# A new opening for layer 0: B loaded in long rows, modulation summed on TensorE, pooling by banded matrices

## The chip, the cores and the metric

One core of a Trainium2 chip runs the whole program. The metric is device time in microseconds (us) for one run of the program; lower is better. The engines are TensorE (PE, with PEld for its weight loads), VectorE (DVE), ScalarE (ACT), GpSimd (POOL) and SyncE (SP), which here only issues DMAs. The queues of SP, ACT and POOL issue DMAs in program order, so a wait in one holds back everything behind it.

## The reference, cut to what matters

A trunk of two layers over 512 tokens of 1024 channels. Only the first half of layer 0 is touched:

```python
def _modulate(x, c, g, w, b):            # adaLN
    m = (c @ w + b)[:, None, :]          # w: 1024 x 3072, one conditioning vector c
    shift, scale, gate = jnp.split(m, 3, axis=-1)
    return _rmsnorm(x, g) * (1.0 + scale) + shift, 1.0 + gate

def _ab_mixer(h, w_in, w_out, ...):
    proj = h @ w_in                      # 1024 -> 512 (ua) + 512 (ub)
    ya = _pool_mixer(ua, pool_w, pool_scale)
    yb = _s5_mixer(ub, ...)
    return jnp.concatenate([ya, yb], axis=-1) @ w_out
```

`_pool_mixer` takes four groups of 128 channels: of group g it takes the mean over the last 2, 4, 8 or 16 tokens (fewer at the start) minus the token itself, times a 128x128 matrix, times a scale. `_s5_mixer` is a diagonal complex state space model, 32 groups of 16 channels with 64 states each, then GELU and a sigmoid gate (GLU). Layer 0 goes on with a squared-ReLU MLP, layer 1 with two attention mixers and another MLP.

## The kernel before, in words

x is held transposed as xT: 8 tiles of 128 channels by 512 tokens. Weights come in slots of 1 MB (1024 x 256) through two buffers. `prep(n)` on ScalarE rounds a slot to w_hi, `prep(n)` on VectorE makes the remainder w_lo (L1151), and a product is three TensorE matmuls: hi by hi, lo by hi, hi by lo (L1502 is the helper that records nearly every product, L1506 that of transposes). A tile of output is 24 matmuls of 512 columns. Slots 0 and 1 (AB_IN) give ub, slots 2 and 3 give ua, slot 4 is GLU, slots 5 to 8 are AB_OUT.

**adaLN.** The four vectors m are c @ w. A row e is a load of 128 x 768 of w (384 KB); eight rows make a unit, four units a modulation. Units 0 to 2 are shift and scale of the first modulation; without them no projection starts. Rows 0 to 7 are multiplied on TensorE (`ada_early`: the six 128x128 blocks of a row are the weights, one column of c is the moving operand), rows 8 to 63 on VectorE (`ada_steps`, L981 and L984) and then summed over partitions (`ada_sums`). Rows 0 to 23 have a ring of 10 buffers, the others a ring of 3. SyncE issues the rows among the slots and waits whenever a ring is full.

**S5.** From lambda and dt VectorE computes powers (pw_re, pw_im, pw_ni), then B times a factor (bz, bd), then F (six operations on 128x2048). GpSimd computes G from C and the powers (six operations on 128x2304, L578 and L586). TensorE transposes F into E (e_re, e_im) and multiplies bd with G into kr, which 16 DMAs copy into the Toeplitz matrices toep. ub goes through DRAM (u_scratch) into runs of 8 tokens (u_run). Then come injections (E by u_run), on VectorE a scan over 64 runs (`chain`, in two halves), and on TensorE the Toeplitz products and the state outputs of both halves. y goes through DRAM into y_t, then GELU and GLU; cat_f (L1287) is the gated result and the last input of AB_OUT.

**Pooling.** GpSimd adds shifted copies of ua (L602 to L611), and TensorE multiplies by pool_w.

**Order on TensorE:** small transposes, C, 4 rows, transposes of x with sums of squares, 4 rows, E, unit sums, kr, slots 0 to 2, injections, slot 3, Toeplitz, state outputs of half 0, sum of unit 3, half 1, sum of unit 4, pooling, GLU, AB_OUT.

## Time and profile before

| | |
|---|---|
| time, median of 3 runs | 1409.36 us (1405.4 to 1412.83) |
| profiled execution, its own time | 1407.79 us |
| its span, first to last instruction | 1406.0 us |
| TensorE busy | 1301.4 us, 93% |
| VectorE, ScalarE, GpSimd busy | 58%, 33%, 11% |
| first projection product, first product of the first MLP | at 108.35 us, at 297.35 us |
| mean granted clock of TensorE | 0.954 |

Times count from the start of the span. The end of a matmul is modelled, so the distance from one record's start to the next tells its price better than its duration. A float32 product that isn't split into hi and lo has two records. The granted clock is the share of 2.4 GHz that the throttle let through: 1.00 is 2.4 GHz, 0.50 is 1.2 GHz.

### The profile page before, as it was taken

How to read it: one execution, taken by the hardware profiler on the slowest of the kernel's cores; microseconds unless marked ns; L12 is line 12 of the kernel's file. 1: busy time of each engine (PE TensorE's matmuls, PEld its weight loads, DVE VectorE, ACT ScalarE, POOL GpSimd, SP SyncE). 2: the span in 40 equal slices, each digit the busy share in tenths (PEclk: the TensorE clock that was granted, in tenths of full speed). 3: DMA queues.
4: the chain of work that ended last, by engine and by line, in shares of the span. 5: the costliest groups of instructions: out<-in, count | busy, mean ns of one | idle time of the engine just before them, and what ended most of it. 6: DMA issues, size and time to landing. Idle time of an engine off the chain costs nothing.

```text
span 1406.0 us, 16180 instructions
## 1 busy us (share of the span) xinstructions
PE 1301.4 (93%) x6140; PEld 1046.0 (74%) x6140; DVE 813.8 (58%) x1132; ACT 458.8 (33%) x605; POOL 157.7 (11%) x172
## 2 busy tenths in 40 slices
PE   4549788899999999999999998999999999999999
PEld 4347686788888888888778895555778888888887
DVE  2989787766555465565446895765364343343432
ACT  1223213233132141221343226777143132241321
POOL 1700440310000000015000000111310000000022
PEclk9768858999999999999999998999999999999999
DMA  8235745735544444442212230000213332223321
GB/s 255 69 97 157 180 131 180 253 120 180 165 163 170 160 157 157 157 157 76 91 60 90 90 101 19 0 1 0 82 53 106 98 105 96 89 89 93 101 74 60
DMA packets 136912, 157.68 MB, mean 112 GB/s; under 512 B 24168, under 2 KB 117536, under 8 KB 136864
## 3 DMA queue, kind: packets, MB, share of 16 engines
q1 hardware_dynamic: 121808, 151.72, 33.2%
q10 hardware_dynamic: 14480, 3.74, 1.4%
q0 software_dynamic: 576, 1.57, 0.3%
q8 instruction: 30, 0.49, 0.1%
q14 instruction: 18, 0.15, 0.0%
HBM read 151.65 MB, written 4.19 MB: 111 GB/s over the span
## 4 chain that ended last, share of the span: by engine, by line
PE 77%; DVE 12%; DMA 4%; ACT 3%; ACTq 2%; issue 1%; POOL 0%; DVEq 0%; SPq 0%
PE psum L1502 76%; DMA ada_ring<-in_ada_w 3%; DVE w_lo L1151 1%; DVE ada_acc L984 1%; ACTq L690 1%; DVE work L1168 1%; DVE bz L955 1%; PE psum L1506 1%; DVE h_lo L1180 1%; DVE work L955 1%; ACT w_hi L704 1%; ACT z_sb L895 1%; DVE s_t L955 1%; DMA u_scratch<-ub 0%; DVE bd L1125 0%
## 5 line engine op out<-in xcount | busy, mean ns | idle before, releaser
L1502 PE MATMUL psum<-h_hi,w_hi 128*128 128x512 f32 x880 | 346.7, 394 | 16.1 <-DVE w_lo L1151 8.0
L1502 PE MATMUL psum<-h_lo,w_hi 128*128 128x512 f32 x880 | 344.2, 391 | 0.0
L1502 PE MATMUL psum<-h_hi,w_lo 128*128 128x512 f32 x880 | 344.0, 391 | 0.0
L704 ACT ACTIVATE w_hi<-w_raw 128x2048 fp32r<-128x2048 f32 x92 | 174.8, 1900 | 354.6 <-PE psum L1502 316.9
L1151 DVE TENSOR_TENSOR w_lo<-w_raw,w_hi 128x2048 fp32r<-128x2048 f32 x92 | 213.8, 2324 | 108.7 <-ACT w_hi L704 108.3
L1502 PEld LDWEIGHTS psum<-h_hi,w_hi 128*128 128x128 f32 x880 | 165.5, 188 | 56.8 <-issue 13.8
L1502 PE MATMUL psum<-a_hi,w_hi 128*128 128x512 f32 x512 | 202.4, 395 | 0.0
L1502 PE MATMUL psum<-a_hi,w_lo 128*128 128x512 f32 x512 | 202.2, 395 | 0.0
L1502 PE MATMUL psum<-a_lo,w_hi 128*128 128x512 f32 x512 | 202.1, 395 | 0.0
L1502 PEld LDWEIGHTS psum<-h_hi,w_lo 128*128 128x128 f32 x880 | 165.4, 188 | 35.9
L1502 PEld LDWEIGHTS psum<-h_lo,w_hi 128*128 128x128 f32 x880 | 165.6, 188 | 34.8
L1299 DVE SCALAR_TENSOR_TENSOR xT<-psum,mods,xT 128x512 f32<-128x512 f32 x80 | 59.2, 749 | 193.3 <-PE psum L1502 193.2
L1344 DVE TENSOR_TENSOR work<-work 128x512 f32<-128x512 f32 x64 | 44.2, 691 | 127.4 <-ACT work L837 126.6
L1502 PEld LDWEIGHTS psum<-a_hi,w_lo 128*128 128x128 f32 x512 | 96.3, 188 | 23.0
L1502 PEld LDWEIGHTS psum<-a_hi,w_hi 128*128 128x128 f32 x512 | 96.3, 188 | 22.7
L1502 PEld LDWEIGHTS psum<-a_lo,w_hi 128*128 128x128 f32 x512 | 96.3, 188 | 22.7
L837 ACT ACTIVATE work<-psum 128x512 f32<-128x512 f32 x64 | 38.2, 598 | 212.3 <-PE psum L1502 212.3
L559 POOL TENSOR_TENSOR sumsq<-xT 128x512 f32<-128x512 f32 x4 | 4.2, 1042 | 724.7 <-DVE xT L1299 724.7
L1334 DVE SCALAR_TENSOR_TENSOR ada_acc<-ada_l_ring,pb,ada_acc 128x768 f32<-128x768 f32 x56 | 60.0, 1072 | 1.1
L1348 DVE TENSOR_TENSOR a_lo<-work,a_hi 128x512 fp32r<-128x512 f32 x64 | 44.3, 693 | 2.5
L563 POOL TENSOR_TENSOR sumsq<-sumsq,work 128x512 f32<-128x512 f32 x24 | 43.5, 1814 | 1.9
L984 DVE SCALAR_TENSOR_TENSOR ada_acc<-ada_ring,pb,ada_acc 128x768 f32<-128x768 f32 x28 | 32.6, 1165 | 18.6 <-DMA ada_ring<-in_ada_w 17.2
(281 smaller groups left out, 1503.6 us busy)
## 6 DMA issues: line engine op xcount, KB each, us to landing
w_raw<-in_mlp_w SPq DMA_DIRECT2D x64, 1024.0 KB, 5.4
ada_l_ring<-in_ada_w SPq DMA_DIRECT2D x64, 384.0 KB, 6.3
ada_ring<-in_ada_w SPq DMA_DIRECT2D x40, 384.0 KB, 4.6
w_raw<-in_cd_w_in SPq DMA_DIRECT2D x14, 1024.0 KB, 5.2
ada_first<-in_ada_w SPq DMA_DIRECT2D x24, 384.0 KB, 3.7
w_raw<-in_ab_w_in SPq DMA_DIRECT2D x4, 1024.0 KB, 7.0
w_raw<-in_ab_w_out SPq DMA_DIRECT2D x4, 1024.0 KB, 7.2
w_raw<-in_cd_w_out SPq DMA_DIRECT2D x4, 1024.0 KB, 5.1
```

The source lines that it names most:

```text
L563: ins = pool.tensor_tensor(sumsq[:, :], sumsq[:, :], work[3][:, 0:L], ALU.add)
L690: act.dma_start(bb[ri][:, :, :], src[0].rearrange("(t g) p c -> (g p) t c", g=2)).then_inc(b_in, 16)
L704: act.activation(w_hi[n % 2][:, :, 0:w], raw[n % 2][:, :, 0:w], ACT.Copy).then_inc(hi_ready, 1)
L837: act.activation(work[t % 2][:, 0:L], bank[(t0 + t) % 4], ACT.Relu)\
L955: own(dve.tensor_tensor(o, a, b, op))
L984: ins = dve.scalar_tensor_tensor(out=acc[:, :], in0=buf[:, at_, :], scalar=pb[:, k:k + 1], in1=acc[:, :], op0=ALU.mult, op1=ALU.add)
L1151: dve.tensor_tensor(w_lo[n % 2][:, :, 0:w], raw[n % 2][:, :, 0:w], w_hi[n % 2][:, :, 0:w].bitcast(F32), SB).then_inc(lo_ready, 1)
L1299: dve.scalar_tensor_tensor(out=xT[:, k, :], in0=bank[t % 4], scalar=mods[:, a, 16 + k:17 + k], in1=xT[:, k, :], op0=M, op1=A).then_inc(dve ...
L1334: ins = dve.scalar_tensor_tensor(out=ada_acc[:, :], in0=src, scalar=pb[:, k:k + 1], in1=ada_acc[:, :], op0=M, op1=A)
L1344: dve.tensor_tensor(work[2][:, 0:L], work[t % 2][:, 0:L], work[t % 2][:, 0:L], M)\
L1348: dve.tensor_tensor(a_lo[:, t, :], work[2][:, 0:L], a_hi[:, t, :].bitcast(F32), SB)\
L1502: return nc.tensor.matmul(o, lhsT, rhs, start=start, stop=stop, **kw)
```

## The change

- B: instead of two loads in pieces of 64 bytes, two loads into 16 partitions of 8 KB each (raw_bn) and 32 TensorE transposes, read by VectorE from PSUM. The loads of C, pool_w and the skip vector are issued later, behind ScalarE's work on x.
- First modulation: rows 0 to 23 all on TensorE (`ada_early`), with 11 buffers. 1/rms is made from x_nat on ScalarE (four squares with sums) and spread by four products (`spread`), instead of eight products with squares.
- Units 3 and 4: on TensorE too (`ada_unit`), unit 3 ahead of the Toeplitz products, unit 4 between the halves of the state outputs. Their ring of 3 shares memory with the powers, cb, bd and skip_d, so SyncE waits for the last copy of kr (mats_out 12) before it issues row 24.
- G: on VectorE, in ten operations, behind the rotation tables, instead of on GpSimd.
- Pooling: ua by pool_w, by tokens (16 products), then four banded matrices that GpSimd builds; GpSimd's adding is gone.
- Order on TensorE: small transposes, B, x, 20 rows, spread, 4 rows, C, slots 0 and 1, E, slots 2 and 3, injections, pooling, kr, unit 3, Toeplitz, half 0, unit 4, half 1, GLU, AB_OUT. ScalarE issues the 16 toep DMAs instead of SyncE.

Its core:

```diff
-ADA_FIRST = 10
+ADA_FIRST = 11
...
-    ADA_PE = 8
+    ADA_PE = 8 * 5
...
-        more_ada(2)
         sp.dma_start(x_nat[:, :, :], x[0].rearrange("(t p) d -> p t d", p=P)).then_inc(x_in, 16)
-        more_ada(12)
+        more_ada(16)
         load(0, slots[0])
-        more_ada(ADA_EARLY - 14)
+        more_ada(ADA_EARLY - 16)
         load(1, slots[1])
-        load(2, slots[2])
...
-        for m in range(RUN):
-            for g2 in range(2):
-                sp.dma_start(
-                    toep[m * C:(m + 1) * C, :, :].rearrange("c (t g) n -> c g t n", g=2)[
-                        :, g2, :, (RUN - 1 - m) * C:],
-                    kr[g2 * C:(g2 + 1) * C, :, 0:(m + 1) * C]).then_inc(toep_in, 16)
-        load(3, slots[3])
-        more_ada(ADA_RING)
-        more_ada(8 - ADA_RING)
-        load(GLU, slots[GLU])
-        load(AB_OUT, slots[AB_OUT])
-        more_ada(16)
+        for n in range(2, AB_OUT + 1):
+            load(n, slots[n])
+        sp.wait_ge(mats_out, 12)
+        more_ada(22)
         load(AB_OUT + 1, slots[AB_OUT + 1])
-        more_ada(4)
+        more_ada(6)
         load(AB_OUT + 2, slots[AB_OUT + 2])
...
+        pool.wait_ge(h_ready, 8)
+        pool.wait_ge(recip_ready, 1)
+        for g in range(4):
+            win = WINDOWS[g]
+            own(pool.memset(band(g), 1.0 / win))
+            own(pool.memset(first_band(g), 1.0 / win))
+            settle()
+            own(pool.tensor_copy(first_band(g)[:, 0:win], recip[:, 0:win]))
+            settle()
+            for t, w in ((band(g), BAND), (first_band(g), PAD)):
+                own(pool.affine_select(out=t, in_=t, compare_op=ALU.is_ge, fill=0.0, base=0,
+                                       pattern=[[1, w]], channel_multiplier=-1))
+            settle()
+            for t, w in ((band(g), BAND), (first_band(g), PAD)):
+                own(pool.affine_select(out=t, in_=t, compare_op=ALU.is_ge, fill=0.0, base=win - 1,
+                                       pattern=[[-1, w]], channel_multiplier=1))
+            settle()
+            own(pool.tensor_tensor(band(g)[:, 0:P], band(g)[:, 0:P], ident[:, :], ALU.subtract))
+            own(pool.tensor_tensor(first_band(g), first_band(g), ident[:, 0:PAD], ALU.subtract))
+        settle()
+        pool.sem_inc(bands, 1)
+        pool.wait_ge(u_out, 16 * 4)
         pool.memset(toep[:, :, :], 0.0).then_inc(toep_zero, 1)
...
+            act.dma_start(raw_bn[:, ri, :, :, :].rearrange("t g p c -> t (g p c)"),
+                          src[0].rearrange("(t g) p c -> t (g p c)", g=2)).then_inc(b_in, 16)
+        act.preload_act_table(ACT.Exp)
...
+            act.activation(xT[:, k, :], bank[k % 4], ACT.Copy).then_inc(xT_out, 1)
+        x_sums = small[:, 52:56]
+        for b in range(NB):
+            own(act.activation(sq_x[:, :], x_nat[:, b, :], ACT.Square, accum_out=x_sums[:, b:b + 1]))
             settle()
-            act.activation(rstd[:, :], rstd[:, :], ACT.Exp, scale=-0.5).then_inc(rstd_ready, 1)
+        act.activation(rms_col, x_sums, ACT.Sqrt, scale=1.0 / D, bias=eps_t[:, 0:1]).then_inc(norm_rms, 1)
+        for ri, src in enumerate((ssm_c_re, ssm_c_im)):
+            for twice in range(2):
+                act.dma_start(c_nat[ri][:, :, twice, :],
+                              src[0].rearrange("(b g) c p -> (g c) b p", b=4)).then_inc(cn_in, 16)
+        act.dma_start(pool_w_t[:, :, :], pool_w[0].rearrange("g c d -> c g d")).then_inc(poolw_in, 16)
+        act.dma_start(skip[:, :], ssm_d[0].rearrange("(t q) -> q t", q=2 * C),
+                      allow_slow_non_contiguous=True).then_inc(d_in, 16)
...
         prep(0)
+        prep(1)
+        act.wait_ge(params_ps, 2)
+        for ri in range(2):
+            for g2 in range(2):
+                part = slice(S * g2, S * g2 + S)
+                own(act.activation(cb[ri][part, :, :],
+                                   bank[4 + ri].rearrange("p (t g c) -> p g t c", g=2, c=C)[part, g2], ACT.Copy))
+        settle()
+        act.sem_inc(c_ready, 1)
         modulate(0)
...
+            prep(n + 2)
+        for i in range(8):
+            act.wait_ge(mats_ps, i + 1)
+            dst = (e_re, e_im)[i // 4][:, (i % 4) * 4:(i % 4) * 4 + 4, :]
+            act.activation(dst.rearrange("p t n -> p (t n)"), bank[4 + i % 2], ACT.Copy).then_inc(mats_out, 1)
+        u_by_runs()
+        for n in (AB_IN + 2, AB_IN + 3):
+            for r in range(2):
+                copy_tile(first_tile[n] + r, ua[:, 2 * (n - AB_IN - 2) + r, :])
+            prep(n + 2)
+        for b in range(NB):
+            act.wait_ge(v_ps, b + 1 if b else NB)
+            act.activation(v_tok[:, b, :], bank[b], ACT.Copy).then_inc(v_copied, 1)
+        for g in range(4):
+            act.wait_ge(pool_ps, g + 1)
+            act.activation(pool_f[:, g, :], bank[g], ACT.Identity, scale=pb[:, 16 + g:17 + g])\
+               .then_inc(cat_mid, 1)
+        for i in range(8, 12):
+            act.wait_ge(mats_ps, i + 1)
+            t = (i - 8) * 4
+            act.activation(kr[:, t:t + 4, :].rearrange("p t n -> p (t n)"), bank[i % 2][0:2 * C, :],
+                           ACT.Copy).then_inc(mats_out, 1)
+        act.wait_ge(mats_out, 12)
+        act.wait_ge(toep_zero, 1)
+        for m in range(RUN):
+            for g2 in range(2):
+                act.dma_start(
+                    toep[m * C:(m + 1) * C, :, :].rearrange("c (t g) n -> c g t n", g=2)[
+                        :, g2, :, (RUN - 1 - m) * C:],
+                    kr[g2 * C:(g2 + 1) * C, :, 0:(m + 1) * C]).then_inc(toep_in, 16)
+        for g in range(4):
+            act.wait_ge(cat_mid, g + 1)
+            act.activation(h_hi[:, g, :], pool_f[:, g, :], ACT.Copy).then_inc(cat_hi, 1)
...
+        token_rstd(0)
...
+        dve.wait_ge(c_ready, 1)
         modulate(0)
...
+            if m == 32:
+                prep(3)
+        dve.wait_ge(d_in, 16)
+        dve.tensor_tensor(skip_d[:, :, :], skip[:, :].unsqueeze(2).to_broadcast([2 * C, GT, C]),
+                          fold[:, :].unsqueeze(1).to_broadcast([2 * C, GT, C]), M).then_inc(powers, 1)
...
+        dve.wait_ge(mats_out, 8)
+        for g_, p_first, p_second, op in ((g_re, pw_re, pw_ni, A), (g_ni, pw_ni, pw_re, SB)):
+            tt(g_[:, :, :, :], by_channel(cb[0]), by_power(p_first), M)
+            for n in (0, GT // 2):
+                w = GT // 2
+                tt(g_tmp[:, :, :, :], by_channel(cb[1], n, w), by_power(p_second, n, w), M)
+                ins = dve.tensor_tensor(g_[:, n:n + w, :, :], g_[:, n:n + w, :, :], g_tmp[:, :, :, :], op)
+                if g_ is g_ni and n:
+                    ins.then_inc(g_ready, 1)
+                else:
+                    own(ins)
...
+        prep(GLU)
+        ada_steps(6)
         ada_collect(3)
+        ada_collect(4)
         ada_gate(0, 4)
-        ada_steps(8)
-        prep(GLU)
-        ada_steps(4)
-        ada_collect(4)
-        ada_steps(2)
+        for g in range(4):
+            dve.wait_ge(cat_hi, g + 1)
+            dve.tensor_tensor(h_lo[:, g, :], pool_f[:, g, :], h_hi[:, g, :].bitcast(F32), SB).then_inc(cat_ready, 1)
         for ct in range(4):
             dve.wait_ge(gelu_hi, ct + 1)
             dve.tensor_tensor(yg_lo[:, ct, :], y_act[:, ct, :], yg_hi[:, ct, :].bitcast(F32), SB)\
                .then_inc(gelu_lo, 1)
...
+        pe.wait_ge(b_in, 16 * 2)
         for ri in range(2):
...
+            for ch in range(C):
+                o = ri * GT * C + ch * GT
+                last = transpose(bank[6][:, o:o + GT], raw_bn[:, ri, :, :, ch].rearrange("t g p -> t (g p)"))
+        last.then_inc(bn_ps, 1)
...
-        for e in range(4):
-            ada_early(e)
+            if e == ADA_EARLY - 1:
+                pe.wait_ge(ada_used_pe, ADA_EARLY)
+                pe.sem_inc(ada_sum, ADA_EARLY // 8)
+        def ada_unit(u):
+            for e in range(8 * u, 8 * u + 8):
+                at_ = e - ADA_EARLY
+                pe.wait_ge(ada_in[at_ % ADA_RING], 16 * (at_ // ADA_RING + 1))
+                for j in range(6):
+                    o = bank[4][:, (u - 3) * 6 + j:(u - 3) * 6 + j + 1]
+                    last = mm(o, ada_ring[:, at_ % ADA_RING, j * P:(j + 1) * P], pb[:, e % 8:e % 8 + 1],
+                              u == 3 and e == 8 * u and j == 0, e == ADA_PE - 1 and j == 5, skip_group_check=True)
+                last.then_inc(ada_used_pe, 1)
+            pe.wait_ge(ada_used_pe, 8 * u + 8)
+            pe.sem_inc(ada_sum, 1)
         pe.wait_ge(x_in, 16)
         for k in range(KC):
             if k >= 4:
-                pe.wait_ge(x_squared, k - 3)
-                x_squares(k - 4)
+                pe.wait_ge(xT_out, k - 3)
             for b in range(NB):
...
+        for e in range(ADA_EARLY):
+            if e == ADA_EARLY - 4:
+                spread(0)
             ada_early(e)
+        pe.wait_ge(cn_in, 16 * 4)
+        for ri in range(2):
+            for b in range(4):
+                last = transpose(bank[4 + ri][:, b * P:(b + 1) * P],
+                                 c_nat[ri][:, b, :, :].rearrange("p w s -> p (w s)"))
+        last.then_inc(params_ps, 1)
...
+        plain_slots(AB_IN, 2, h_ready, 0)
+        pe.wait_ge(c_ready, 1)
         pe.wait_ge(f_ready, 1)
         for i in range(8):
...
+        for n in (AB_IN + 2, AB_IN + 3):
+            slot_ready(n)
+            for r in range(2):
+                tile(n, first_tile[n] + r, r)
+        pe.wait_ge(mats_out, 8)
+        injections()
+        pe.wait_ge(poolw_in, 16)
+        pe.wait_ge(act_drain, drains[first_tile[GLU] - 1][1])
+        for b in range(NB):
+            for g in range(4):
+                last = mm(bank[b][:, g * P:(g + 1) * P], ua[:, g, b * P:(b + 1) * P], pool_w_t[:, g, :],
+                          g == 0, g == 3, skip_group_check=True)
+            last.then_inc(v_ps, 1)
+        pe.wait_ge(bands, 1)
+        pe.wait_ge(v_copied, NB)
+        for g in range(4):
+            d_cols = slice(g * P, (g + 1) * P)
+            mm(bank[g][:, 0:PAD], v_tok[:, 0, d_cols], first_band(g), True, False, skip_group_check=True)
+            mm(bank[g][:, PAD:BAND], v_tok[:, 0, d_cols], band(g)[:, PAD:], False, False, skip_group_check=True)
+            for b in range(1, NB):
+                w = min(BAND, L - b * P)
+                last = mm(bank[g][:, b * P:b * P + w], v_tok[:, b, d_cols], band(g)[:, 0:w], False, b == NB - 1,
+                          skip_group_check=True)
+            last.then_inc(pool_ps, 1)
         pe.wait_ge(g_ready, 1)
         pe.wait_ge(bd_ready, 1)
+        pe.wait_ge(powers, 1)
+        pe.wait_ge(cat_mid, 4)
         for i in range(8, 12):
-            pe.wait_ge(mats_out, i - 1)
+            if i >= 10:
+                pe.wait_ge(mats_out, i - 1)
             for r in range(4):
...
+                o = bank[i % 2][0:2 * C, r * P:(r + 1) * P]
                 for n_, (b_, g_) in enumerate(((bd[0], g_re), (bd[1], g_ni))):
-                    last = mm(o, b_[:, t, :], g_[:, t, 0:RUN, :].rearrange("p m c -> p (m c)"),
-                              n_ == 0, n_ == 1)
+                    mm(o, b_[:, t, :], g_[:, t, 0:RUN, :].rearrange("p m c -> p (m c)"), n_ == 0, False,
+                       skip_group_check=True)
+                last = mm(o[:, 0:C], ident[0:2 * C, 0:2 * C], skip_d[:, t, :], False, True, skip_group_check=True)
             last.then_inc(mats_ps, 1)
...
+        pe.wait_ge(inj_read, 1)
+        ada_unit(3)
         pe.wait_ge(toep_in, 16 * 2 * RUN)
-        pe.wait_ge(act_drain, drains[first_tile[GLU] - 1][1])
+        pe.wait_ge(mats_out, 12)
...
             if half == 0:
-                pe.wait_ge(inj_read, 2)
-                ada_sums(8 * 4, 3)
-        ada_sums(8 * 5, 4)
+                ada_unit(4)
```

## Rows read from the trace of the kernel before

**Rows 1.** Page: TensorE's busy tenths in 40 slices of 35.15 us.
```profile
PE   4549788899999999999999998999999999999999
```
**Rows 2.** Timeline, opening, engines other than TensorE: start us, us, what [idle before].
```profile
25.41 0.21 ACT L708 ACTIVATE sm<-pb 128x16 f32<-128x16 f32 x1
...
39.95 4.33 POOL L578 TENSOR_TENSOR g_re<-cb,pw_re 128x2304 f32<-128x2304 f32 x1 [34.46 <-DVEq L1083]
40.35 4.22 DVE L955 TENSOR_TENSOR work<-bb,sm 128x256 f32<-128x256 f32 x1
...
83.98 2.29 DVE L1143 TENSOR_TENSOR f_im<-f_im,f_tmp 128x2048 f32<-128x2048 f32 x1
```
**Rows 3.** Timeline of TensorE, from the start to the first projection product.
```profile
21.65 10.23 PE L1502 MATMUL psum<-pb,ada_first 128*128 128x1 f32 x48
31.75 3.65 PE L1506 MATMUL psum<-ident,x_nat 128*128 128x128 f32 x16
...
46.60 3.60 PE L1502 MATMUL psum<-sq_x,ones 128*128 128x512 f32 x8
...
50.04 7.47 PE L1502 MATMUL psum<-pb,ada_first 128*128 128x1 f32 x48
...
108.35 0.77 PE L1502 MATMUL psum<-h_hi,w_hi 128*128 128x512 f32 x1 [5.79 <-DVE h_lo L1180]
```
**Rows 4.** Windows: length; busy us of PE, PEld, DVE, ACT, POOL; granted clock, DMA share, GB/s.
```profile
10.00:15.00 5.00, 0.00 (x0) 0.00 (x0) 0.00 (x0) 0.00 (x0) 0.00 (x0) 1.00 1.05 386
52.00:53.00 1.00, 1.00 (x11) 1.00 (x11) 1.00 (x1) 0.86 (x2) 1.00 (x1) 1.00 0.62 86
56.00:57.00 1.00, 1.00 (x7) 1.00 (x6) 1.00 (x1) 0.00 (x0) 1.00 (x1) 0.50 0.78 163
92.00:102.00 10.00, 10.00 (x92) 9.66 (x90) 6.33 (x7) 3.82 (x8) 0.00 (x0) 1.00 0.26 90
170.70:184.50 13.80, 13.80 (x64) 13.70 (x64) 13.63 (x19) 1.88 (x1) 12.95 (x12) 0.50 0.06 24
```
**Rows 5.** Timeline of TensorE and ScalarE, from the matrices to GLU.
```profile
87.48 0.60 ACT L750 ACTIVATE e_re<-psum 128x512 f32<-128x512 f32 x1 [34.61 <-PE psum L1506]
...
92.28 1.14 ACT L750 ACTIVATE e_im<-psum 128x512 f32<-128x512 f32 x2 [0.20 <-PE psum L1506]
...
101.16 0.59 ACT L754 ACTIVATE kr<-psum 32x512 f32<-32x512 f32 x1 [1.16 <-PE psum L1502]
...
133.32 0.60 ACT L762 ACTIVATE ub<-psum 128x512 f32<-128x512 f32 x1 [4.84 <-PE psum L1502]
...
149.34 0.49 PE L1502 MATMUL psum<-u_run,e_re 128*64 128x64 f32 x4 [5.18 <-DMA u_run<-u_scratch]
...
195.14 0.70 PE L1502 MATMUL psum<-s_t,g_re 64*128 64x63 f32 x4 [0.83 <-DVE s_t L1263]
...
202.26 1.09 ACT L794 ACTIVATE y_run<-psum 128x512 f32<-128x512 f32 x2 [9.53 <-PE psum L1502]
...
215.94 0.63 ACT L804 ACTIVATE y_act<-y_t 128x512 f32<-128x512 f32 x1 [6.84 <-DMA y_t<-y_scratch]
```
**Rows 6.** Timeline of VectorE and of SyncE's queue, same stretch.
```profile
117.83 11.43 SPq L484 DMA_DIRECT2D toep<-kr  x16
...
194.40 0.69 DVE L1263 TENSOR_TENSOR s_t<-s_re,s_im 128x512 f32<-128x512 f32 x1
...
225.17 2.28 DVE L1151 TENSOR_TENSOR w_lo<-w_raw,w_hi 128x2048 fp32r<-128x2048 f32 x1
...
236.15 4.20 DVE L1287 TENSOR_TENSOR cat_f<-gate_t,y_act 128x512 f32<-128x512 f32 x4
```
**Rows 7.** Page: DMA issues with KB each and us to landing.
```profile
ada_ring<-in_ada_w SPq DMA_DIRECT2D x40, 384.0 KB, 4.6
...
x_nat<-in_x SPq DMA_DIRECT2D x1, 2048.0 KB, 10.7
```

More of the change, by code:

```diff
@@ L42 @@
 PAD = 16
+BAND = P + PAD
 H, HD = 8, 64
@@ L349, in trunk @@
     cn_in = sem("cn_in")
-    x_squared = sem("x_squared")
+    bn_ps = sem("bn_ps")
+    xT_out = sem("xT_out")
+    recip_ready = sem("recip_ready")
+    bands = sem("bands")
+    v_ps = sem("v_ps")
+    v_copied = sem("v_copied")
     sq_ready = sem("sq_ready")
     u_in = sem("u_in")
-    ua_pad = sem("ua_pad")
-    pooled = sem("pooled")
     pool_ps = sem("pool_ps")
@@ L806, in _ @@
             act.activation(yg_hi[:, ct, :], y_act[:, ct, :], ACT.Copy).then_inc(gelu_hi, 1)
-        for g in range(4):
-            act.wait_ge(pool_ps, g + 1)
-            act.activation(h_hi[:, g, :], bank[4 + g], ACT.Identity, scale=pb[:, 16 + g:17 + g])\
-               .then_inc(cat_hi, 1)
         for m in range(4):
@@ L1278, in _ @@
                .then_inc(gelu_lo, 1)
-        for g in range(4):
-            dve.wait_ge(cat_hi, g + 1)
-            dve.scalar_tensor_tensor(out=h_lo[:, g, :], in0=bank[4 + g], scalar=pb[:, 16 + g:17 + g],
-                                     in1=h_hi[:, g, :].bitcast(F32), op0=M, op1=SB).then_inc(cat_ready, 1)
         prep(AB_OUT)
```

291 lines of the change are left out of this document (86 added, 205 removed).

## The prediction

> **What bounds the kernel now.** I read the page first. TensorE's slices stand at 9 nearly throughout, but of the first eight only the fourth does [rows 1]: everything ahead of about 297 us is one long opening (adaLN modulation, S5 matrices, layer 0's mixers), and the change touches only that. After it the MLPs run with TensorE back to back; I leave them, and the output projection's own stretch, as they are. So the question is when the projection AB_OUT can start.
>
> Then I read the chain of waits and the timelines. Up to the first projection product at 108.35 us [rows 3] VectorE carries the path, with three visible delays. ScalarE's queue is held by issuing the loads of C and B in small pieces, and its first activation starts at 25.41 [rows 2]. While GpSimd makes the G matrices, a VectorE operation on 256 elements takes 4.22 us, as long as GpSimd's own 4.33 [rows 2]: the two engines take turns. Last, VectorE does 16 of the 24 first adaLN rows. Behind that product the path alternates: two slots of products to 133.32, u through DRAM, injections at 149.34, slot 3, Toeplitz products at 170.70 [rows 4], state outputs to 202.26, y through DRAM, and cat_f at 236.15 [rows 5, 6]. From cat_f on the work and its order stay.
>
> The row that matters most is TensorE's adaLN row, a load of 128x768 against one column: six products, each two records of the trace. 48 records, four rows, take 10.23 us: 2.56 us a row. The other 48 take 7.47 us [rows 3], and the windows say why: at granted clock 1.00 (2.4 GHz) the records go about 0.107 us apart, and then, with TensorE busy the whole time, the clock falls to 0.50 (1.2 GHz) and they go 0.213 apart [rows 4]. So here the clock fell while TensorE did nothing but such rows without a gap. The Toeplitz products run 13.8 us without a gap too, and theirs stays at 0.50 [rows 4]. The clock printed as 1.00 ahead of the first change says little; the 0.213 spacing at 21.65 does.
>
> **The opening, to the first product.** B arrives in 8 KB rows, C and pool_w are queued later, and Exp is preloaded, so the 17 us of ScalarE's wait and GpSimd's 22 us in VectorE's way both go. VectorE then ends F about 40 us earlier than 86.3 [rows 2]: its set-up starts near 9 instead of 25.7 us, the stretch under GpSimd shrinks to some 5 us, and four adaLN steps between the F operations go. That is no longer the path, because TensorE now does all 24 rows, in order:
> - transposes of B: 32 at no more than 0.23 us, from about 8 us: to 15.4. x is issued near 1.7 and has landed by 12.4 at the old 10.7 us [rows 7], so it is there.
> - transposes of x: 32 at 0.228 [rows 3]: to 22.7.
> - 24 adaLN rows at 2.56: 61.4, less 3.0 for a first stretch at the high clock, as at 50 us [rows 3]; plus the 1/rms spread, four 128-column products at 0.45, 1.8: to 82.9. DMA isn't the limit: at the 386 GB/s of the opening [rows 4] a row of 393 KB lands each 1.0 us, and 11 buffers are ahead. SyncE's queue, held by the ring until row 12 is used, issues slot 1 near 55 us, early enough.
> - transposes of C, eight, 1.8, four copies into cb on ScalarE 1.9 (256 elements each, at most the 0.60 of 512 [rows 5]; I take 0.47); VectorE's mods and w_lo of slot 0 (2.7) lie beside these: 86.6. Modulation to the first product 2.4: **89.0**, against 108.35. Gain 19.3 us.
>
> **From the first product to cat_f.** Before: 236.15 - 108.35 = 127.8 us. After, in TensorE's new order:
> - slots 0 and 1: 133.32 - 108.35 = 25.0. E matrices, which were ahead of it: ScalarE's tile copy and issue 1.0, w_hi 1.9, eight copies from 87.48 to the eighth's start, 5.3 [rows 5]: 8.2. Slots 2 and 3: 96 products at 0.227: 21.8. Injections 5.1 (the 5.2 us wait ahead of them goes: u has landed).
> - the new pooling: 16 products of 128 columns at 0.225 (eight records of a 512-column product pair in 3.60 us is 0.90 for 512 columns [rows 3]) 3.6; four ScalarE copies 2.4; bands, four times 560 columns, 3.9; last copy 0.6: 10.5.
> - kr: 7.1, as from 93.95 to the last copy at 101.16 [rows 5], 16 small products for D at about 0.11, 1.8, and a copy 0.6: 9.5. Before, it lay ahead of the modulation.
> - unit 3: SyncE waits for the whole of kr before it issues a row (its ring now holds the powers and C), so issue 0.4 and landing 4.6 [rows 7] 5.0 are open, and then 8 rows at 2.56: 20.5. TensorE idles just before and then does nothing but such rows, and both times before that gave 1.2 GHz, so I take that.
> - Toeplitz 13.8; state outputs, first half, 7.1; unit 4 20.5, its loads ahead three at a time.
> - second half 7.1 (195.14 to 202.26 [rows 5]), y_run to the third GELU 13.7, to the last yg_lo 3.1; then w_lo of AB_OUT and six adaLN steps up to cat_f, 236.15 - 225.17 = 11.0 [rows 5, 6]: 34.9.
>
> Sum 25.0 + 8.2 + 21.8 + 5.1 + 10.5 + 9.5 + 5.0 + 20.5 + 13.8 + 7.1 + 20.5 + 34.9 = 181.9, which is 54.1 more than before. Net 54.1 - 19.3 = **34.8 us later** at cat_f and at the end.
>
> **What is hidden.** VectorE after modulate(0), ended near 100: w_lo, rotations 22, G in ten operations (16 us, by 2.29 us for 2048 elements [rows 2]) end near 143; injections end near 149; the scan chain needs two times 11.6 (the second one of before, from 183.5 to the row at 194.40 [rows 6]), to 172, against Toeplitz at 194. So GpSimd's bands (some 40 small operations, at most 9 us in VectorE's way) cost nothing; without that cover they would cost those 9. The 16 toep DMAs move to ScalarE's queue behind kr: 11.43 us of issues [rows 6] and a landing of 5, done some 17 us after kr, under unit 3's 25.5. What is queued behind them there, h_hi of the pooling, isn't wanted before GLU. h_lo of the pooling leaves the stretch behind GELU (2.7 us), but VectorE's six steps of ada and y's trip cover it.
>
> **Bounds.** A row on TensorE is at least 1.28 (high clock) and at most 2.56 plus a late load. A unit was done by VectorE in 12.3 us with loads three deep (195.4 to 207.7), which is the floor of two units together: 24.6 instead of 41.0. Transposes of B may take half: -4. Injections, pooling and kr at the low clock would cost 16 us more; I take the high one, since the 128-column products of kr ran at 1.00 [rows 4]. Landings beside the small toep pieces may be twice 4.6: +5. DVE terms are off the path.
>
> **Rivals.** (1) The clock stays high through the adaLN rows, since TensorE is never idle there; then 24 rows end 28 us sooner and the units cost 16 less: 1443 - 44 = 1399. For it: the first 3 us at 50 us. Against it: the fall to 0.50 right behind them. By the Trainium skill, "TensorE: Matmul & The Clock Gate", section on HAM oscillation, only idle gaps bring the clock down, which would give this rival's 1399; the trace speaks against that here, the fall at 53 us came with TensorE busy throughout [rows 4]. (2) The ending on no change: the clock is high in part (transposes between rows, state outputs ahead of unit 4), and the units go at the DMA's pace. It decides where about 30 us of the 58 (opening) and 41 (units) come back: 1402 to 1416. (3) Later still: pooling and kr fall to 1.2 GHz because ScalarE's copies interrupt them, and loads collide with toep: 1443 + 16 = 1459. For it: TensorE waits four times there; against: these waits are short, 0.6 to 2.4 us.
>
> **Numbers.** The profiled execution took 1407.8 us around its span of 1406.0; 1407.8 + 34.8 = 1442.6. It lies 1.6 below the median of the runs shown, so 1443. Chances: as summed, 1428 to 1454, 0.73; (3) 0.13; (1) 0.08; (2) 0.06. The range goes from 1420 to 1462 and leaves out both faster cases. About 0.5%, 7 us, is what a measurement of this kernel can tell from no change: faster 0.08, same 0.06, slower 0.86.
>
> **What would show it.** The first product near 89 us; 288 adaLN records from 22 to 83 us, 0.213 apart at clock 0.50; VectorE idle from about 45 to 83; unit 3 and 4 as two blocks of 96 records, 20 us each, on both sides of Toeplitz and the first half; cat_f near 271. If those records are 0.107 apart, the prediction fails on the clock. If TensorE waits long ahead of Toeplitz or the second half for something else, on the order of work.

## The result and the profile after

The change makes the kernel slower: 1447.93 us median (1447.62 to 1452.41, 4 runs) against 1408.03 (1405.4 to 1412.83, 4 runs), a ratio of 1.0287 with a 95% interval of 1.0251 to 1.0322. 1443 was predicted, in a range of 1420 to 1462. The profiled execution's span is 1445.9 us, 39.9 more than before.

TensorE is busier than before, 95% of the span against 93%. Its slices (36.1 us each now) differ in the first nine, and further on in one alone, 8 for 9. They answer to [rows 1]; the row under them is the granted clock in tenths:

```profile
PE   6989798889999999999999998999899999999999
PEclk8579855899999999999999998999999999999999
```

The timeline of TensorE after the change, from the rows of the opening to unit 4 (start us, us, what, idle before); it answers to [rows 3] and [rows 5]:

```profile
23.09 46.36 PE L1493 MATMUL psum<-pb,ada_first 128*128 128x1 f32 x240
69.31 2.05 PE L1493 MATMUL psum<-rstd,ones 128*128 128x128 f32 x8
71.15 10.24 PE L1493 MATMUL psum<-pb,ada_first 128*128 128x1 f32 x48
...
87.69 0.77 PE L1493 MATMUL psum<-h_hi,w_hi 128*128 128x512 f32 x1 [4.21 <-DVE h_lo L1162]
...
174.07 10.37 PE L1493 MATMUL psum<-pb,ada_ring 128*128 128x1 f32 x48 [4.25 <-DMA ada_ring<-in_ada_w]
185.68 2.72 PE L1493 MATMUL psum<-pb,ada_ring 128*128 128x1 f32 x12 [1.24 <-DMA ada_ring<-in_ada_w]
189.18 7.84 PE L1493 MATMUL psum<-pb,ada_ring 128*128 128x1 f32 x36 [0.78 <-DMA ada_ring<-in_ada_w]
197.32 13.89 PE L1493 MATMUL psum<-u_run,toep 128*128 128x64 f32 x64 [0.30 <-PE psum L1493]
...
218.21 20.64 PE L1493 MATMUL psum<-pb,ada_ring 128*128 128x1 f32 x96
```

To read here: the first projection product starts 20.7 us earlier (87.69 against 108.35), although 288 records of adaLN rows now stand ahead of it. Behind it two new blocks stand on both sides of the Toeplitz products, 23 and 20.6 us long, eight rows each. The windows of the same stretches (length; busy us of PE, PEld, DVE, ACT, POOL; granted clock, DMA share, GB/s), beside [rows 4]:

```profile
23.00:26.00 3.00, 3.00 (x30) 3.00 (x29) 2.59 (x13) 2.97 (x6) 0.00 (x0) 1.00 0.21 37
30.00:81.00 51.00, 51.00 (x240) 51.00 (x241) 14.71 (x11) 4.05 (x3) 0.00 (x0) 0.50 0.45 134
...
197.00:218.00 21.00, 20.70 (x129) 20.59 (x128) 0.00 (x0) 0.00 (x0) 0.00 (x0) 0.50 0.08 22
218.00:239.00 21.00, 20.85 (x100) 20.68 (x99) 0.62 (x1) 1.08 (x2) 3.58 (x6) 0.50 0.63 181
```

The rows begin at 1.00, 30 records in 3 us; between 26 and 30 us the clock falls, and from 30 us on there are 240 in 51 us, 0.2125 apart, at 0.50, with TensorE busy for all of the 51 us. The timeline of VectorE and of the queues of SyncE and ScalarE after the change, which answers to [rows 6]:

```profile
81.60 0.18 DVE L1083 TENSOR_TENSOR mods<-psum,pa 128x18 f32<-128x18 f32 x1 [36.42 <-PEq L1532]
...
170.47 75.13 SPq L474 DMA_DIRECT2D ada_ring<-in_ada_w  x22
...
170.47 10.72 ACTq L781 DMA_DIRECT2D toep<-kr  x16
...
236.86 0.62 DVE L975 TENSOR_SCALAR ada_acc_b<-ada_ring,pb 128x768 f32<-128x768 f32 x1 [64.90 <-DMA ada_ring<-in_ada_w]
...
274.43 3.86 DVE L1278 TENSOR_TENSOR cat_f<-gate_t,y_act 128x512 f32<-128x512 f32 x4
```

VectorE stands 36.4 us in the opening and 64.9 us behind the chain while TensorE does rows; row 24 is issued at 170.47, against 130.75 before, since its ring now waits for kr. cat_f comes at 274.4 against 236.1: 38.3 us later.

### The profile page after: what moved, and what is told of

Its sections match the earlier page's. It is cut to its first block, busy times and chain, and to the rows that moved or that the text cites. A ratio compares the mean times of both kernels' runs of the same rounds, so it can differ in the third digit from the quotient of the medians.

```text
span 1445.9 us, 17017 instructions
## 1 busy us (share of the span) xinstructions
PE 1379.1 (95%) x6596; PEld 1126.9 (78%) x6596; DVE 763.8 (53%) x1109; ACT 464.0 (32%) x615; POOL 114.9 (8%) x178
## 4 chain that ended last, share of the span: by engine, by line
PE 88%; DVE 4%; ACT 3%; DMA 3%; issue 1%; ACTq 0%; POOL 0%; DVEq 0%
PE psum L1493 87%; PE psum L1497 2%; DMA ada_ring<-in_ada_w 2%; DVE work L1152 1%; DVE h_lo L1162 1%; DVE w_lo L1145 1%; DMA raw_bn<-in_ssm_b_im 1%; ACT z_sb L889 1%; DMA y_scratch<-y_run 1%; ACT w_hi L678 0%; DVE ada_acc L978 0%; DVE cat_f L1278 0%; ACT h_hi L719 0%; DMA y_t<-y_scratch 0%; ACT pT L896 0%
## 5 line engine op out<-in xcount | busy, mean ns | idle before, releaser
L1493 PEld LDWEIGHTS psum<-h_hi,w_hi 128*128 128x128 f32 x880 | 166.0, 189 | 58.8 <-issue 11.8
L1493 PEld LDWEIGHTS psum<-h_hi,w_lo 128*128 128x128 f32 x880 | 166.0, 189 | 36.1
L1493 PEld LDWEIGHTS psum<-a_hi,w_lo 128*128 128x128 f32 x512 | 96.3, 188 | 23.0
L1493 PEld LDWEIGHTS psum<-a_lo,w_hi 128*128 128x128 f32 x512 | 96.3, 188 | 22.7
L1493 PEld LDWEIGHTS psum<-a_hi,w_hi 128*128 128x128 f32 x512 | 96.3, 188 | 22.7
L1493 PEld LDWEIGHTS psum<-pb,ada_first 128*128 128x128 f32 x288 | 56.7, 309 | 0.0
L1493 PE MATMUL psum<-pb,ada_first 128*128 128x1 f32 x288 | 56.6, 334 | 0.0
L1493 PE MATMUL psum<-pb,ada_ring 128*128 128x1 f32 x192 | 41.6, 352 | 6.3 <-DMA ada_ring<-in_ada_w 6.3
```

What stands on the lines that cost most here:

```text
L1493: return nc.tensor.matmul(o, lhsT, rhs, start=start, stop=stop, **kw)
```

## The experiments

e1 to e4 ran on one chip, e5 to e12 on another; each ratio is to the kernel before on the same chip (its median was 1405.4 to 1406.5 us there), and where kernels of both chips are compared, the difference is that of the ratios, times 1406 us. "First" is the first projection product, "Toeplitz" its first product, both in us of the profiled execution's span. From cat_f to the end all fourteen take 1170 to 1177 us, so the place of cat_f tells the time to within 7 us. Some of these 7 us arise in layer 1, which no kernel here changes: in e8 36 products of its attention, at 1009.5 us, took 12.3 us at a mean granted clock of 0.76, in the changed kernel the same 36, at 1016.7, took 9.3 at 1.00. e4 and e9 have the 12.2 or 12.3 as well (their profiled executions took 1399.1 and 1400.3 us, 5.5 and 6.3 above their medians). So a difference of a few us in time is read together with cat_f.

| kernel | median us | ratio, 95% interval | first | Toeplitz | cat_f |
|---|---|---|---|---|---|
| before | 1408.0 | 1 | 108.4 | 170.7 | 236.1 |
| after | 1447.9 | 1.0287 [1.0251, 1.0322] | 87.7 | 197.3 | 274.4 |
| e1: after, units 3, 4 on VectorE | 1431.8 | 1.0180 [1.0134, 1.0226] | 88.1 | 191.9 | 256.8 |
| e2: e1, rows 8 to 23 too | 1413.7 | 1.0048 [1.0033, 1.0062] | 68.9 | 172.7 | 238.4 |
| e3: after, filler products | 1489.0 | 1.0576 [1.0539, 1.0614] | 107.9 | 225.9 | 315.2 |
| e4: before, B in long rows | 1393.6 | 0.9901 [0.987, 0.9932] | 94.7 | 155.2 | 220.1 |
| e5: e2, kr early | 1397.6 | 0.9943 [0.9923, 0.9963] | 71.0 | 152.6 | 223.0 |
| e6: e5, VectorE's order | 1390.7 | 0.9893 [0.9876, 0.991] | 71.4 | 153.4 | 219.4 |
| e7: e4, G behind F | 1398.0 | 0.9947 [0.993, 0.9963] | 96.3 | 155.3 | 221.4 |
| e8: after, kr early | 1444.3 | 1.0264 [1.0225, 1.0303] | 90.5 | 188.5 | 265.4 |
| e9: e6, ring's rows first | 1394.0 | 0.9907 [0.9887, 0.9926] | 71.1 | 163.0 | 222.3 |
| e10: e9, rows ahead of F | 1396.7 | 0.9932 [0.9915, 0.995] | 61.2 | 167.6 | 227.2 |
| e11: e4, G on VectorE | 1390.0 | 0.9874 [0.9843, 0.9904] | 88.9 | 149.1 | 213.6 |
| e12: e11, G and kr later | 1396.4 | 0.9931 [0.9912, 0.9951] | 76.2 | 152.2 | 220.3 |

### Rows taken back from TensorE (e1, e2) and filler between them (e3)

```diff
-    ADA_PE = 8 * 5
+    ADA_PE = 24
...
-        ada_unit(3)
...
-                ada_unit(4)
+                pe.wait_ge(inj_read, 2)
+                ada_sums(8 * 4, 3)
+        ada_sums(8 * 5, 4)
```

In e2 it is `ADA_PE = 8`, and `ada_steps(16)` stands behind F on VectorE.

> The changed kernel, with units 3 and 4 back on VectorE (rows 24 to 39 multiplied there, six sums on TensorE between the halves of the state outputs and behind them), everything else as changed: rows 0 to 23 of the opening stay on TensorE. Theory (the loss is TensorE's own work on the path behind the injections): unit 3 (26.8 us from the last copy of kr with its wait) and unit 4 (20.5 us) leave the path, and the Toeplitz products wait for toep alone, which lands about 15 us behind kr. That puts cat_f at 243 instead of 274.5 and the time at about 1417, 31 under the changed kernel. Rival A (the path is set by the ring's loads, whoever uses them): VectorE's 16 rows of 1.02 us come when the loads let them, the sums hold TensorE as long, and under 10 us come back. Rival B (the trip of y hides it): no more than 5 us.

> As the first, and rows 8 to 23 of the first modulation are on VectorE too, in its wait behind F (36.4 us in the changed kernel), so that TensorE multiplies rows 0 to 7 alone, spreads 1/rms, transposes C and sums the two units. Theory: F is done at 45.2, 16 rows of 1.02 us take it to 61.5, sums and scale to 63, and the first projection product starts at about 68 instead of 87.7: about 20 us under the kernel with only units 3 and 4 moved, about 1397. Rival (the loads, or slot 1, bound the opening): rows 19 to 23 wait for their buffers and slot 1 for its turn behind them, and under 8 us are gained.

```diff
+            mm(bank[5][:, 0:256], ident[:, :], x_nat[:, 0, 0:256], True, True)
             pe.wait_ge(ada_in0[e % ADA_FIRST], 16 * (e // ADA_FIRST + 1))
...
+                mm(bank[6], ident[:, :], xT[:, 0, :], True, True)
                 pe.wait_ge(ada_in[at_ % ADA_RING], 16 * (at_ // ADA_RING + 1))
```

> The changed kernel, with one useless product ahead of each adaLN row on TensorE: ident by 256 columns of float32 in the opening (24 of them) and by 512 columns in units 3 and 4 (16 of them). Their results are not used. Theory (a row costs 2.56 us because one-column products leave the clock at 0.50, and dense products would raise it): rows take 1.28 us, and with the filler's 0.43 or 0.85 about 1.8 in the opening and 2.2 in the units; the opening gets about 15 us shorter, the units 5, and the Toeplitz products behind them run at clock 1.00. Time about 1425. Rival (the clock stays at 0.50 whatever fills the gaps, or a row is bound by its weight loads or its DMA): each filler is added at its price at 0.50, 24 x 0.85 and 16 x 1.7, and the time goes to about 1490.

e1 gave back 15 us (1.0287 to 1.0180) of the expected 31. TensorE's timeline in e1 shows where the rest stayed:

```profile
191.87 13.88 PE L1495 MATMUL psum<-u_run,toep 128*128 128x64 f32 x64 [21.66 <-DMA toep<-kr]
...
229.69 2.69 PE L1495 MATMUL psum<-ones,ada_acc 128*128 128x1 f32 x12 [7.14 <-DVE ada_acc L978]
243.18 0.77 PE L1495 MATMUL psum<-yg_hi,w_hi 128*128 128x512 f32 x1 [10.80 <-DVE yg_lo L1274]
```

Unit 3 gone, TensorE waits 21.7 us for toep, whose last pieces landed at 191.8, not at 186: just 5.4 us ahead of the old start. Unit 4 gone, the second half ends at 222.5 instead of 246.1. Of those 23.6 us cat_f sees 17.6: from the third GELU to cat_f it takes 19.5 us (237.3 to 256.8), not 14.3 (260.1 to 274.4), because yg_lo now stands in VectorE's queue behind rows that wait for their loads, and GLU waits for it. The 15 us lie between the theory's 31 and rival A's under 10: TensorE's own rows were the loss in part, and toep's landing and the ring's loads took about half of it back.

e2 behaved as expected in the opening: its first product came at 68.85 (68 expected) against 88.1, and the time was 18.1 us less (20 expected; the 1397 written down also counted on e1's 31). It has a first product 39.5 us ahead of the kernel before, and yet is 7 us slower. The loss lies between the first product and Toeplitz: 103.9 us, against 62.4 before.

e3 decided for the rival. TensorE's timeline in e3, and a window of it:

```profile
26.44 0.68 PE L1493 MATMUL psum<-x_nat,ident 128*128 128x256 f32 x2
26.96 1.40 PE L1493 MATMUL psum<-pb,ada_first 128*128 128x1 f32 x12
28.21 1.06 PE L1493 MATMUL psum<-x_nat,ident 128*128 128x256 f32 x2
29.06 2.56 PE L1493 MATMUL psum<-pb,ada_first 128*128 128x1 f32 x12
```
```profile
60.00:100.00 40.00, 40.00 (x167) 38.02 (x167) 0.00 (x0) 1.91 (x1) 0.00 (x0) 0.50 0.14 46
```

Up to 28 us a row costs 1.25 (26.96 to 28.21) at the high clock; then the clock falls, as it did between 26 and 30 us without filler, and a row takes 2.4 to 2.6 again beside the filler's 0.85 to 1.0. In the units, where the filler has 512 columns and 1.8 us of every 4.3, it is 0.50 too from the second row on; the first row, behind kr's products and a wait of 3.0 us, still took 1.36 (194.23 to 195.59). The time went up by 41 us. Some dense products between the rows don't bring the clock back here; whether more of them would was not tried.

### The place of kr (e5, e8), VectorE's order (e6) and the ring's (e9)

e5 against the changed kernel, on VectorE, on TensorE and on GpSimd's queue; the old places of the same lines are left out (e5 also has e1's and e2's edits, e8 has not):

```diff
         modulate(0)
         prep(1)
+
+        dve.wait_ge(d_in, 16)
...
+        for g_, p_first, p_second, op in ((g_re, pw_re, pw_ni, A), (g_ni, pw_ni, pw_re, SB)):
+            tt(g_[:, :, :, :], by_channel(cb[0]), by_power(p_first), M)
...
+        pe.wait_ge(g_ready, 1)
+        pe.wait_ge(bd_ready, 1)
+        pe.wait_ge(powers, 1)
+        for i in range(8, 12):
+            pe.wait_ge(mats_out, i - 1)
...
         for n in (AB_IN + 2, AB_IN + 3):
             slot_ready(n)
...
+        pool.wait_ge(mats_out, 12)
+        pool.wait_ge(toep_zero, 1)
+        for m in range(RUN):
+            for g2 in range(2):
+                pool.dma_start(
...
```

> As e2 (units 3 and 4 and rows 8 to 23 on VectorE), with one more part undone, the place of kr: VectorE computes G right behind prep(1), ahead of the rotation tables, TensorE multiplies kr behind E and ahead of slots 2 and 3, and GpSimd's queue issues the 16 toep DMAs while those slots run. Theory (what e2 still loses behind its first product, 103.9 us to the first Toeplitz product against 62.4 in the kernel before, is kr in the open and the 21.7 us wait for toep's landing): that wait goes, the Toeplitz products start at about 151 instead of 172.7, cat_f at about 215 instead of 238.4, and the time is about 1390. Rival A (the ring's loads of rows 24 to 63 and VectorE, which has them all, set the end of AB_OUT): under 10 us of the 21.7 reach the first MLP. Rival B (G ahead of the tables only moves the wait to the chain): the state outputs wait for VectorE and the gain is under 5 us.

> The changed kernel with the place of kr alone undone, as in e5 (G ahead of the rotation tables, kr ahead of slots 2 and 3, toep issued by GpSimd's queue); all rows of units 0 to 4 stay on TensorE. Theory (TensorE's own work behind the injections is the path, units 3 and 4 above all, and it's long whatever toep does): only the wait of unit 3 for its first rows and its ring goes, 26.8 to 20.5 us, so 6 us come back: about 1441. Rival (the late kr is itself most of the loss, as the step from e2 to e5 gave back 16 us): 12 us or more come back.

e5: the Toeplitz products start at 152.6 (151 expected), and they take 7.3 us at clock 1.00, not 13.9 at 0.50: TensorE comes to them from denser work and a wait of 0.8 us. The view of the tile toep in e5 (ns of one product: least, median, most; start of the first and of the last):

```profile
L1496 PE MATMUL psum<-u_run,toep x64: 275/275/294, 152.6 to 159.6; 128*128 128x64 f32 x64
```

The time is about 15 us below e2's (0.9943 against 1.0048), not 23: the new wait is VectorE's rows, in e5's timeline of TensorE, between the two halves:

```profile
178.45 2.69 PE L1496 MATMUL psum<-ones,ada_acc 128*128 128x1 f32 x12 [14.76 <-DVE ada_acc L979]
```

e8 is the same move while all rows stay on TensorE. Its time is 3 us lower (1.0264 against 1.0287), but the two intervals overlap widely: neither 0 nor the expected 6 is excluded. The traces tell more. cat_f comes 9.0 us earlier, although the first product comes 2.8 later: the same 240 records of the opening took 49.0 us, not 46.4, since the clock had fallen by 26 us and not between 28 and 29. From the first product to cat_f e8 is thus 11.8 us shorter. Unit 3 with its wait takes 17.7 us from the last copy ahead of it, not 26.9: there is no wait for its first row, and its first three rows ran at the high clock. Behind cat_f 5.6 us are lost again, at least 3 of them in layer 1's products named above. So the path is the theory's, through both units, which take 17.4 and 20.6; its 6 us were too few, and the time alone doesn't decide. TensorE's timeline in e8:

```profile
170.78 4.08 PE L1493 MATMUL psum<-pb,ada_ring 128*128 128x1 f32 x36
175.50 12.73 PE L1493 MATMUL psum<-pb,ada_ring 128*128 128x1 f32 x60 [0.64 <-DMA ada_ring<-in_ada_w]
```

The first line is three rows in 4.1 us, 1.36 each, the second five in 12.7, 2.55 each. So the late kr costs 15 us when the units are gone (e2 to e5: 15.4 at cat_f), and 3 in time or 9 at cat_f while the units stand there. The difference is about what the faster Toeplitz products give back in e5 (6.6 us) and not in e8, where rows at the low clock stand ahead of them; that this is the reason is argued, not shown.

e6 against e5:

```diff
+        ada_steps(8)
         dve.wait_ge(inj_ps, 1)
...
         prep(GLU)
-        ada_steps(8)
         ada_collect(3)
         ada_gate(0, 4)
         ada_steps(8)
-        ada_steps(4)
         ada_collect(4)
-        ada_steps(2)
...
+            if ct == 2:
+                ada_steps(2)
...
-        ada_steps(6)
+        ada_steps(10)
```

> As e5, and VectorE's own order behind the tables changed: unit 3's eight rows ahead of the chain, unit 4's ahead of the pooling remainders, and only two rows of unit 5, not six, ahead of the last two yg_lo. In e2 GLU's first product waited 12.8 us for yg_lo, 5 us longer than the third GELU, because h_lo and rows stood ahead of it in VectorE's queue. Theory (VectorE's order and the ring's loads are now the bound): 5 to 10 us under e5. Rival (rows ahead of the chain hold the states back): no gain, or slower by up to 8 us.

e6 is 6.9 us below e5, as expected (5 to 10); GLU starts at 194.56. Its chain of waits alternates between VectorE and the ring's loads from 125 us on:

```profile
125.18 1.03 SPq L474
126.25 11.58 DMA ada_ring<-in_ada_w
```

e9 against e6:

```diff
-        for n in range(2, AB_OUT + 1):
-            load(n, slots[n])
+        load(2, slots[2])
+        load(3, slots[3])
         sp.wait_ge(mats_out, 12)
-        more_ada(22)
+        more_ada(8)
+        load(GLU, slots[GLU])
+        load(AB_OUT, slots[AB_OUT])
+        more_ada(14)
```

> As e6, with SyncE issuing rows 24 to 31 as soon as kr is copied, ahead of the loads of GLU's slot and AB_OUT's first, which wait for prep(2) and prep(3). In e6 the first row is issued at 125 although kr is copied some 12 us earlier, and the chain of waits from 125 to 260 runs over the ring's loads. Theory (the ring of three, fed late, bounds the stretch up to the first MLP): the rows behind it move 5 us or more forward and the time falls by 3 to 6 us, to about 1386. Rival (VectorE, busy with tables until 124, couldn't have used them, and each load takes its 3 to 6 us anyway): within 2 us of e6.

e9 wasn't faster (1394.0 against 1390.7; the intervals overlap). The rows were issued 8.5 us earlier, but GLU's slot was then loaded late, and ScalarE's queue, where its w_hi stands ahead of the copies of ua, held the pooling up. ScalarE's timeline in e9:

```profile
144.12 1.91 ACT L689 ACTIVATE w_hi<-w_raw 128x2048 fp32r<-128x2048 f32 x1 [16.35 <-DMA w_raw<-in_glu_w]
```

Toeplitz started 9.6 us later than in e6. That is neither of the two stories written down; e9 doesn't tell what the ring alone would give. (Its profiled execution was the slowest of its four.)

> As e9, and in the opening VectorE multiplies rows 8 to 23 ahead of F, which it computes behind modulate and prep(1) instead; kr goes between slots 2 and 3 and prep(2) ahead of G. Theory (the first product waits for rows on VectorE behind F, 13.7 us): it starts at about 62 instead of 68 to 71, the rows' landing being the next limit, and the injections some 5 us earlier; as the ring bounds what follows, 2 to 5 us of it reach the time. Rival (VectorE's total of rows, F, G, tables and chain bounds the injections in any order): no gain.

In e10 (on VectorE F behind prep(1) and prep(2) ahead of G, on TensorE kr between slots 2 and 3) the first product starts at 61.2, and nothing of those 10 us arrives: 1396.7 against e9's 1394.0, with overlapping intervals, and Toeplitz at 167.6 against 163.0. It carries e9's fault as well, and F's 14 us on VectorE now stand behind the first product (72.0 to 86.0), so work was moved and not removed. That no gain came is what its rival said; what bounds e10 it doesn't isolate.

### Single parts of the change on the kernel before (e4, e7, e11, e12)

```diff
-            act.dma_start(bb[ri][:, :, :], src[0].rearrange("(t g) p c -> (g p) t c", g=2)).then_inc(b_in, 16)
+            act.dma_start(raw_bn[:, ri, :, :, :].rearrange("t g p c -> t (g p c)"),
+                          src[0].rearrange("(t g) p c -> t (g p c)", g=2)).then_inc(b_in, 16)
...
+                last = transpose(bank[4][:, o:o + GT], raw_bn[:, ri, :, :, ch].rearrange("t g p -> t (g p)"))
```

> The kernel before, with one part of the change alone: B in long rows and 32 transposes on TensorE, behind those of C. Theory (what held the opening of the kernel before was B's landing in pieces of 64 bytes): VectorE starts on bz at 24 to 26 instead of 39.9, F and the rows behind it are done some 14 us earlier, and the first projection product starts at about 94 instead of 108.35; 1393 to 1396. Rival (C's four loads ahead in the same queue, x, or the landing of the adaLN rows holds the opening): under 6 us.

e7 has this one line more, ahead of G on GpSimd:

```diff
+        pool.wait_ge(f_ready, 1)
```

> e4 (the kernel before, B in long rows) with one wait more: GpSimd starts G only when F is ready, instead of at once. In e4 the VectorE operations between the two G stretches are long only while GpSimd computes: bz from bz and work takes 3.5 us (0.2 for its neighbours' kind without it), four copies of bd 18.6. Theory (VectorE and GpSimd hold each other up over SBUF, and bd and F are on the path of the opening while G isn't): bd is done by about 32, F by 46, rows 8 to 23 follow as they land, under G, at 1.02 us each, and the first projection product starts at 77 to 80 instead of 94.7: about 1380. Rival (the rows' scalar_tensor_tensor is held up by G too): the rows take 27 us longer and the first product stays at 95 or later.

e4: 12.7 us faster than the kernel before on the same chip (1406.3), the first product at 94.67, as written. VectorE's timeline in e4, while GpSimd computes G from 27.75 to 54.8:

```profile
28.14 0.42 DVE L958 TENSOR_TENSOR work<-psum,sm 128x256 f32<-128x256 f32 x1
28.60 3.53 DVE L958 TENSOR_TENSOR bz<-bz,work 128x256 f32<-128x256 f32 x1
32.16 0.43 DVE L958 TENSOR_TENSOR bz<-psum,sm 128x256 f32<-128x256 f32 x1
...
36.40 18.56 DVE L1129 COPY bd<-bz 64x256 f32<-64x256 f32 x4
```

And in e7, where G waits for F, VectorE's operations and GpSimd's first:

```profile
28.20 0.42 DVE L959 TENSOR_TENSOR bz<-bz,work 128x256 f32<-128x256 f32 x1
...
30.03 1.25 DVE L1130 COPY bd<-bz 64x256 f32<-64x256 f32 x4
...
48.99 16.30 DVE L988 SCALAR_TENSOR_TENSOR ada_acc<-ada_first,pb,ada_acc 128x768 f32<-128x768 f32 x4
```
```profile
49.16 4.80 POOL L581 TENSOR_TENSOR g_re<-cb,pw_re 128x2304 f32<-128x2304 f32 x1 [43.66 <-DVE f_im L1148]
```

bd was done by 31.3 us instead of 55, but then the adaLN rows took 4 us each under G, not 1.02, and the first product came at 96.26. The rival had it: the wait moves with G, whatever VectorE does under it, and the 1380 of the theory became 1398.0, 4 to 7 us above e4. What read one operand from PSUM in e4 took 0.42 beside GpSimd's operations; what read SBUF alone waited. The Trainium skill, "SBUF — State Buffer", section "Who interferes with whom", says of the port pair that both engines share that whoever issues first gets it for the whole instruction, and that a VectorE instruction with two inputs in SBUF contends with a GpSimd one that reads SBUF. These rows agree: 3.53 us for bz from bz and work in e4, 0.42 in e7.

e11 against e4, the first of the six operations on either engine:

```diff
-        tt(g_re[:, :, :, :], bc(cb[0]), bp(pw_re), ALU.mult)
...
+        tt(g_re[:, :, :, :], bc(cb[0]), bp(pw_re), M)
...
```

> e4 (the kernel before, B in long rows) with one part of the change more: VectorE computes G (six operations on 128x2304, about 16.4 us by the changed kernel's ten) behind F, instead of GpSimd at the same time as bz and bd. Theory (VectorE and GpSimd exclude each other while GpSimd computes G: e4's bz and bd took 27 us of which some 23 were waiting): the 27 us of GpSimd's G, through which VectorE stood, become 16.4 of VectorE's own, and the first projection product moves from 94.7 to about 86: 1385 to 1388. Rival (in e4 the rows' landing, not VectorE, is what is late): no gain, 1393 or more.

> e11, with G and kr behind the first products, as the change has them, but not as late: VectorE computes G behind prep(1), ahead of prep(2) and the tables, TensorE multiplies kr between slots 1 and 2, GpSimd's queue clears toep and issues its DMAs; powers, cb, bd and skip_d lie in toep's memory, so that the ring of three keeps its own, and SyncE issues rows 24 to 31 right behind the loads of slots 2 and 3. Rows 8 to 63 stay on VectorE, pooling on GpSimd. Theory (with the opening at 68 to 72 and nothing of kr, toep or the ring in the open, the 125 us from the first product to cat_f of e4 stay): first product at about 71, cat_f at about 197, 1370 to 1375. Rival (VectorE and the ring's loads need the time from 60 to 260 anyway, as e9 and e10 hint): 1385 or more.

e11: six operations of 2.56 us, 15.5 in all, the first product at 88.9 (86 expected) and 1390.0. Against e4 that is about 4 us less, and the intervals of the two ratios overlap; cat_f comes 6.5 us earlier. e12, with G and kr behind the first products, has its first product at 76.2 but Toeplitz at 152.2 at the low clock and cat_f at 220.3, and took 1396.4: its rival's 1385 or more, and slower than e11. The chain of waits there is mostly VectorE's own work from 71 to 130 (w_lo, G, tables), then it alternates with the ring's loads.

## Why the prediction was right, and where it was off

- **"first projection product: 89.0"**: 87.69. The rows' term, 61.4 less 3.0 and the 1.8 of the spread, was to end at 82.9; it ended at 81.4. That these 16 rows on TensorE are the price was shown by e2, 18.1 us less without them.
- **Luck in the opening**: its start came out right (transposes of x done at 23.1, "to 22.7") by two errors that cancel. TensorE's timeline after the change:

```profile
14.00 3.71 PE L1497 MATMUL psum<-ident,raw_bn 16*128 16x16 f32 x32 [1.19 <-DMA raw_bn<-in_ssm_b_im]
17.64 5.61 PE L1497 MATMUL psum<-ident,x_nat 128*128 128x128 f32 x32
```

  B's transposes began at 14.0 and not at "about 8", since B landed only then; they took 3.6 us and not 7.4, and those of x 5.5 and not 7.3.
- **"From the first product to cat_f", 181.9**: 186.7. Slots 0 and 1, E, slots 2 and 3, unit 4 and Toeplitz came within 0.3 us of their terms. Injections took 3.9, not 5.1; the pooling 11.7, not 10.5; the stretch behind the second half's start 35.4, not 34.9. Unit 3 with its wait took 26.9, not 25.5: its first load was there after 3.6 us, not 5.0, but the eight rows took 23.3, not 20.5, 2.0 of it in waits for their loads.
- **The mis-sized term is kr**: "9.5" was 12.1. The 16 small products for D were put at 0.11 us each. TensorE's timeline of one group of kr after the change, up to the next, and in e4, where it has no such product:

```profile
168.32 0.41 PE L1493 MATMUL psum<-g_re,bd 128*32 128x128 f32 x2
...
169.04 0.41 PE L1493 MATMUL psum<-g_re,bd 128*32 128x128 f32 x2
```
```profile
85.75 0.38 PE L1506 MATMUL psum<-g_ni,bd 128*32 128x128 f32 x2
...
86.18 0.38 PE L1506 MATMUL psum<-g_ni,bd 128*32 128x128 f32 x2
```

  With the small product a group takes 0.72 us (168.32 to 169.04), without it 0.43 (85.75 to 86.18). So each costs 0.29, 4.6 us in all and not 1.8.
- **cat_f 34.8 us later**: 38.3, and 39.9 at the end of the span. The opening came 1.3 us earlier than summed and the rest 4.8 later, so the net is 3.5 off: part of the second error is hidden by the first. The 1.6 beyond cat_f I didn't trace to a cause; the ring's loads stand in the chain of waits there.
- **Rivals (1) and (2)**, the clock high through the rows: excluded, by the windows and by e3. **Rival (3)**, pooling and kr at 1.2 GHz: no, the window from 147 to 170 us has clock 1.00.
- **VectorE idle from about 45 to 83**: from 45.2 to 81.6. **"toep is done under unit 3's 25.5"**: right, and e1 shows by how little, 5.4 us.

What the sum hid: it said what stands on the path, not what each piece is worth when taken away. Units 3 and 4 were 47 us of it and gave back 15 (e1); the late kr was 12 us of it and was worth 3 in time, or 9 at cat_f, in one surrounding (e8) and 15 in another (e2 to e5).

**Where the expected gain went.** B in long rows is worth 12.7 us by itself (e4), G off GpSimd perhaps 4 more (e11; 6.5 at cat_f). The rows on TensorE take back 18 in the opening and 15 behind the injections, and kr behind the pooling, with toep in the open and the ring locked until then, 15; these three were taken out one after the other, and e8 shows that the order matters. The new pooling and 1/rms from ScalarE were not run apart from the rest, so what they are worth is open. The best versions, e11 and e6, are 1.3% and 1.1% faster than the kernel before; they can't be told apart. In both, the chain of waits from 125 or 130 us to the first MLP alternates between VectorE and single loads of the ring. Whether a larger ring would loosen that was not tried.

## What to carry to other kernels

Before work moves to the engine that looks idle, price it at the clock that this work itself leaves there: a matrix-vector row was 1.02 us on VectorE and 2.56 on TensorE, and the products behind it ran at the low clock too. When something is moved behind a queue or into memory that another thing must leave first (kr, toep, the ring), ask when the next load can be issued, not only when the product can run. Take a change of many parts apart on both kernels: here B's load carried nearly all of the gain, and the rows on TensorE and the late kr took it back. A difference of 3 us in time can hide 9 at the place that was changed (e8): read the place too.
